# Host-transposed activations with the rms factor applied behind the projections, and a first refill of five ring slots in halves

**Profile.** How to read it: one execution, slowest core, us unless ns; L and a number is a source line. 1 busy time by engine, 2 the same in 40 slices (tenths; PEclk the granted TensorE clock), 3 DMA queues, 4 the chain that set the end, 5 groups by cost and what they waited for, 6 DMA issues and landing times.

```text
span 1174.7 us, 13588 instructions
## 1 busy us (share of the span) xinstructions
PE 1125.1 (96%) x5603; PEld 531.5 (45%) x5603; DVE 389.0 (33%) x719; ACT 275.7 (23%) x430; POOL 67.4 (6%) x88
## 2 busy tenths in 40 slices
PE   8999999999999999999999999999999999999987
PEld 7779988885333333333333333333333333333322
DVE  5767776663322222222222322222212121222212
ACT  6765364342111111111111111111101020111001
POOL 6423400000000000000000000000000000000000
PEclk9999999999999999999999999999999999999999
DMA  7664449987999999999999999999999999999996
GB/s 281 212 228 151 159 148 387 420 329 304 421 432 433 432 430 430 433 434 433 431 428 433 431 432 433 428 428 433 434 434 431 428 433 432 434 425 427 428 426 258
DMA packets 27395, 451.20 MB, mean 384 GB/s; under 512 B 3616, under 2 KB 3744, under 8 KB 7264
## 3 DMA queue, kind: packets, MB, share of 16 engines
q1 hardware_dynamic: 25344, 447.23, 90.4%
q10 hardware_dynamic: 2016, 3.48, 1.0%
HBM read 449.65 MB, written 1.05 MB: 384 GB/s over the span
## 4 chain that ended last, share of the span: by engine, by line
PE 62%; DMA 29%; DVE 4%; issue 1%; ACT 1%; POOL 1%; another core or an unknown queue 1%; DVEq 0%; SPq 0%; ACTq 0%; POOLq 0%
PE aux L1772 25%; DMA ring<-w_up_dram 25%; PE acc L1574 12%; PE aux L1850 11%; DMA ring<-w_down_dram 4%; PE acc L1567 3%; PE aux L1669 3%; PE acc L1755 2%; DVE w_lo L955 1%; PE aux L1679 1%; PE aux L1802 1%; PE aux L1829 1%; POOL rstd L601 1%; DVE pick_w L1237 1%
## 5 line engine op out<-in xcount | busy, mean ns | idle before, releaser
L1772 PE MATMUL aux<-ring,xgT 128*64 128x512 f32 x2048 | 462.5, 601 | 27.0 <-DMA ring<-w_up_dram 25.5
L1772 PEld LDWEIGHTS aux<-ring,xgT 128*64 128x64 f32 x2048 | 149.0, 138 | 313.4 <-issue 265.4
L1850 PE MATMUL aux<-ring,aT 128*64 128x512 f32 x992 | 225.0, 595 | 0.6 <-DMA ring<-w_down_dram 0.6
L1317 DVE TENSOR_SCALAR glu<-aux 128x512 f32<-128x512 f32 x32 | 22.1, 692 | 374.1 <-PE aux L1772 374.1
L1850 PEld LDWEIGHTS aux<-ring,aT 128*64 128x64 f32 x992 | 67.9, 136 | 114.7 <-issue 113.1
L955 DVE TENSOR_TENSOR w_lo<-raw,w_hi 128x1024 fp32r<-128x1024 f32 x80 | 100.8, 1283 | 43.7 <-ACT w_hi L716 43.1
L896 ACT ACTIVATE sig<-glu 128x512 f32<-128x512 f32 x32 | 20.2, 630 | 394.8 <-DVE glu L1317 394.8
L716 ACT ACTIVATE w_hi<-raw 128x1024 fp32r<-128x1024 f32 x80 | 83.5, 1058 | 75.8 <-PE acc L1574 46.5
L905 ACT ACTIVATE y_hi<-aux,slot_w 128x512 fp32r<-128x512 f32 x31 | 21.3, 687 | 246.7 <-PE aux L1850 246.7
L1574 PE MATMUL acc<-w_hi,hT_hi 128*128 128x512 f32 x188 | 74.7, 397 | 1.9 <-DVE hT_lo L967 1.9
L1574 PE MATMUL acc<-w_lo,hT_hi 128*128 128x512 f32 x188 | 73.2, 390 | 0.0
(11 more groups left out here) (325 smaller groups left out, 1029.6 us busy)
## 6 DMA issues: line engine op xcount, KB each, us to landing
ring<-w_up_dram SPq DMA_DIRECT2D x48, 4096.0 KB, 48.2
ring<-w_down_dram SPq DMA_DIRECT2D x24, 4096.0 KB, 45.9
ring<-w_up_dram SPq DMA_DIRECT2D x31, 2048.0 KB, 44.8
raw<-w_front_dram SPq DMA_DIRECT2D x39, 1024.0 KB, 5.1
ring<-w_down_dram SPq DMA_DIRECT2D x13, 2048.0 KB, 12.9
ring<-w_down_dram SPq DMA_DIRECT2D x12, 512.0 KB, 30.7
ring<-w_up_dram SPq DMA_DIRECT2D x2, 1024.0 KB, 4.8
bias_gate<-b_gate_dram ACTq DMA_DIRECT2D x3, 512.0 KB, 6.9
```

Of the source, the lines that this page charges most:

```text
L1317: nc.vector.tensor_scalar(glu[:], bank_glu[:], LIMIT, None, ALU.min).then_inc(glu_ready, 1)
L1772: ins = nc.tensor.matmul(bank[64 * half:64 * half + 64, :], xgT[:, k], w_rows[:, c0 + half * W:c0 + (half + 1) * W], start=(k == 0), stop= ...
L1850: ins = nc.tensor.matmul(bank[64 * half:64 * half + 64, :], turned[:, j, 64 * ff_half:64 * ff_half + 64], w_rows[:, half * W:(half + 1) * ...
```

**Old kernel.**

- measured, median of three: 1177.59 us (1176.6 to 1177.9)
- profiled execution, its own time: 1176.49 us
- span in the profile: 1174.7 us
- PE busy: 1125.1 us (96%)
- DVE busy: 389.0 us (33%)
- ACT busy: 275.7 us (23%)
- moved by DMA: 451.20 MB, mean 384 GB/s

**Computes.**

```python
def rms_norm(x, g, eps):
    y = x * lax.rsqrt(jnp.mean(x * x, axis=-1, keepdims=True) + eps)
    return y * g

h = rms_norm(x, norm1_g, NORM_EPS)
p = h @ w_in                      # fq fk fv f_logit cu cc cb xq g_logit
q, k = rms_norm per head of fq, fk, QK_EPS
log_f = log_sigmoid(f_logit + b_forget)
y_fox = forgetting_attention(q, k, fv, log_f)
y_conv = cb * causal_short_conv(cc * cu, conv_w)
mk, mv = split(rms_norm(mem, mem_norm_g, NORM_EPS) @ w_mem_kv)
y_mem = memory_cross_attention(rms_norm(xq), rms_norm(mk), mv)
gates = sigmoid(g_logit + b_gate)
x1 = x + sum(gates * (branch_i @ w_branch_i)) @ w_out
h2 = rms_norm(x1, norm2_g, NORM_EPS)
# moe: all 32 experts' w_up (1024 x 2048) and w_down (1024 x 1024) are read
out = x1 + sum_e combine[:, e] * (clamped_swiglu(h2 @ w_up[e] + b_up[e]) @ w_down[e] + b_down[e])
```

**Modification.** The host passes x and memory a second time, transposed. These are multiplied by the gain of the norm and split directly, with no rstd; the row-wise rstd is applied to the results of the projections instead: folded into the rstd of the head norms, as a scale in the copies of v, mv and in the gates, by a broadcast row in the convolution, and in the forget logits. The chain square, rstd, scale, transpose before the first product and the jobs `hT` and `mT` go. The forget products take both weight parts in one stationary operand. Of the first refill, slots 0, 1, 2, 4 and 5 are loaded in two halves, each as soon as the products with that half are done.

```diff
@@ constants and jobs
+HALF_SLOTS = [0, 1, 2, 4, 5]
+MT_STEP = 2
-    jobs = [(-1, "hT", g) for g in range(4)]
-    jobs += [(0, "logit_f", 0)]
-    jobs += [(1 + g // 2, "mT", g) for g in range(4)]
+    jobs = [(0, "logit_f", 0)]
...
+    jobs += [(10, "r_rows", 0)]
@@ SyncE
+            xT = xT_d.rearrange("p (k s) -> p k s", k=KD)
+            for h, loaded in ((0, raw_half_loaded), (1, raw_loaded[0])):
+                ks = slice(h * KD // 2, (h + 1) * KD // 2)
+                sp.dma_start(xT_raw[:, ks], xT[:, ks]).then_inc(xT_loaded[h], 16)
+                sp.dma_start(raw[0][:, 2 * h:2 * h + 2], piece_source(0)[:, 2 * h:2 * h + 2]).then_inc(loaded, 16)
+            load_piece(1)
             for t in range(NT):
                 sp.dma_start(x1[:, t], x_d[t * P:(t + 1) * P, :]).then_inc(x_loaded[t], 16)
-
-            for h, loaded in ((0, raw_half_loaded), (1, raw_loaded[0])):
-                sp.dma_start(raw[0][:, 2 * h:2 * h + 2], piece_source(0)[:, 2 * h:2 * h + 2]).then_inc(loaded, 16)
+            load_piece(2)
+            sp.dma_start(memT_raw[:].rearrange("p k s -> p (k s)"), memT_d).then_inc(memT_loaded, 16)
+            load_piece(3)
             for t in range(NT):
-                sp.dma_start(mem_sb[:, t], mem_d[t * P:(t + 1) * P, :]).then_inc(mem_loaded[t], 16)
+                sp.dma_start(mem_tok[:, t], mem_d[t * P:(t + 1) * P, :]).then_inc(mem_loaded[t], 16)
...
-            first_up = w_up[RING // CHUNKS, 0:UP_RUN * P, :].rearrange("(p j) n -> p j n", p=P)
-            first_rows = ring[:, 0].rearrange("p (j n) -> p j n", j=UP_ROWS)
-            sp.wait_ge(row_used, 1)
-            sp.dma_start(first_rows[:, 0], first_up[:, 0]).then_inc(row_loaded, 16)
-            chunk_used(sp, 0)
-            sp.dma_start(first_rows[:, 1], first_up[:, 1]).then_inc(slot_loaded[0], 16)
-            for g in [*range(RING + 1, before), *ups_first[:-ROW_CHUNKS]]:
+            for s in range(CHUNKS):
+                g = RING + s
+                if s not in HALF_SLOTS:
+                    chunk_used(sp, s)
+                    load_next(g)
+                    continue
+                expert, run = g // CHUNKS, s // 2
+                src = w_up[expert, run * UP_RUN * P:(run + 1) * UP_RUN * P, :] if s < UP_CHUNKS else w_down[expert]
+                src = src.rearrange("(p j) n -> p (j n)", p=P)
+                n = slot_bytes // 8
+                at = 2 * n * (s % 2)
+                sp.wait_ge(half_slot_used, HALF_SLOTS.index(s) + 1)
+                sp.dma_start(ring[:, s, 0:n], src[:, at:at + n]).then_inc(half_loaded[s], 16)
+                chunk_used(sp, s)
+                sp.dma_start(ring[:, s, n:2 * n], src[:, at + n:at + 2 * n]).then_inc(slot_loaded[s], 16)
+            for g in [*range(RING + CHUNKS, before), *ups_first[:-ROW_CHUNKS]]:
@@ GpSimd: rstd of x and mem kept as eps-scaled means for the head norms
-            def rstd_of(n, width, count, eps):
+            def rstd_of(n, width, count):
                 pool.wait_ge(ss_ready[n], 1)
+                if n < 2:
...
+                    chained(nc.gpsimd.tensor_scalar(qcols[:, 2 + NT * n:2 + NT * (n + 1)], ms[:, 0:count], QK_EPS, None,
+                                                    ALU.mult))
+                else:
...
+                    chained(nc.gpsimd.tensor_tensor(
+                        means, means, qcols[:, own:own + NT].unsqueeze(2).to_broadcast([P, NT, count // NT]),
+                        ALU.add))
                 nc.gpsimd.tensor_tensor(rstd[:, STAT[n]:STAT[n] + count], ms[:, 0:count], minus_half[:, 0:count],
                                         ALU.pow).then_inc(rstd_ready, 1)
@@ ScalarE
+            def hi_of(raw_T, hi, gains, g, done):
+                for k in (2 * g, 2 * g + 1):
+                    ins = nc.scalar.activation(hi[:, k], raw_T[:, k], ACT.Copy, scale=cols[:, gains + k:gains + k + 1])
+                ins.then_inc(done, 1)
...
+                if kind == "r_rows":
                     act.wait_ge(aux_ready, j + 1)
+                    block_done(act, ("mv",))
+                    nc.scalar.activation(r_row[:], bank[:, 0:SEQ], ACT.Copy)
+                    nc.scalar.activation(r_row_2[:], bank[:, 0:SEQ], ACT.Square).then_inc(free, 1)
...
-                elif kind == "cu":
-                    block_done(act, b)
-                    for i in range(2):
-                        ins = nc.scalar.activation(conv_cu[:, 2 * i:2 * i + 2],
-                                                   banks[i][:].rearrange("p (c s) -> p c s", c=2), ACT.Copy)
...
                 if step == 0:
+                    act.wait_ge(cols_loaded, 16)
                     for h in range(2):
+                        act.wait_ge(xT_loaded[h], 16)
+                        hi_of(xT_raw, hT_hi, C_G1, h * 2, hT_hi_done)
+                        split_hi(0, (0,)) if h == 0 else hi_of(xT_raw, hT_hi, C_G1, 3, hT_hi_done)
+                        hi_of(xT_raw, hT_hi, C_G1, 1, hT_hi_done) if h == 0 else split_hi(0, (1,))
...
                 if step + 1 < NP:
                     split_hi(step + 1)
+                if step == 0:
+                    squares_of(0, x1, x_loaded, (gate, prob))
+                if MT_STEP <= step < MT_STEP + KD // 2:
+                    act.wait_ge(memT_loaded, 16)
+                    hi_of(memT_raw, mT_hi, C_GM, step - MT_STEP, mT_hi_done)
+                if step == MT_STEP + 1:
+                    squares_of(1, mem_tok, mem_loaded, (prob, score))
@@ VectorE
+                if kind == "cu":
...
+                        ins = nc.vector.tensor_tensor(conv_cu[:, 2 * i:2 * i + 2],
+                                                      banks[i][:].rearrange("p (c s) -> p c s", c=2),
+                                                      r_row_2[:].unsqueeze(1).to_broadcast([P, 2, SEQ]), ALU.mult)
...
+                    nc.vector.tensor_tensor(conv_out[:], conv_out[:],
+                                            r_row[:].unsqueeze(1).to_broadcast([P, KB, SEQ]),
+                                            ALU.mult).then_inc(dve_step, 1)
...
-            for t in range(NT):
-                dve.wait_ge(rstd_ready if t else rstd_tile0, 1)
-                nc.vector.tensor_scalar(xs[:, t], x1[:, t], rstd[:, STAT[0] + t:STAT[0] + t + 1], None, ALU.mult).then_inc(xs_ready, 1)
...
+            def lo_of(raw_T, hi, lo, gains, g, hi_ready, done):
+                dve.wait_ge(hi_ready, g + 1)
+                for k in (2 * g, 2 * g + 1):
+                    ins = nc.vector.scalar_tensor_tensor(lo[:, k], raw_T[:, k], cols[:, gains + k:gains + k + 1],
+                                                         plain_f32(hi[:, k]), ALU.mult, ALU.subtract)
+                ins.then_inc(done, 1)
+            dve.wait_ge(cols_loaded, 16)
+            lo_of(xT_raw, hT_hi, hT_lo, C_G1, 0, hT_hi_done, hT_lo_done)
+            split_lo(0, (0,))
+            for g in (1, 2, 3):
+                lo_of(xT_raw, hT_hi, hT_lo, C_G1, g, hT_hi_done, hT_lo_done)
+                if g == 1:
+                    split_lo(0, (1,))
...
+                if MT_STEP <= step < MT_STEP + KD // 2:
+                    lo_of(memT_raw, mT_hi, mT_lo, C_GM, step - MT_STEP, mT_hi_done, mT_lo_done)
@@ TensorE
-                if kind == "mT":
...
+                if kind == "r_rows":
...
+                    for t in range(NT):
+                        ins = nc.tensor.matmul(bank[:, t * P:(t + 1) * P],
+                                               rstd[:, STAT[0] + t:STAT[0] + t + 1].to_broadcast([P, P]), ident[:],
...
                     for k in range(KD):
-                        for c, (a, w) in enumerate(((hT_hi, wf_hi), (hT_lo, wf_hi), (hT_hi, wf_lo))):
-                            ins = nc.tensor.matmul(bank[0:FOX_H, 0:SEQ], w[:, k], a[:, k],
...
+                        for c, a in enumerate((hT_hi, hT_lo)):
+                            ins = nc.tensor.matmul(bank[0:2 * FOX_H, 0:SEQ],
+                                                   wf_parts[:, k].rearrange("p a h -> p (a h)"), a[:, k],
...
-            for t in range(NT):
-                pe.wait_ge(xs_ready, t + 1)
-                for g in range(4):
-                    for k in (2 * g, 2 * g + 1):
-                        ins = nc.tensor.transpose(aux[g][:, (k % 2) * SEQ + t * P:(k % 2) * SEQ + (t + 1) * P],
-                                                  xs[:, t, k * P:(k + 1) * P], ident[:])
...
-                        if rows_apart and c == 0:
-                            pe.wait_ge(row_loaded, 16)
+                        if halves_apart and c in HALF_SLOTS:
+                            pe.wait_ge(half_loaded[c], 16)
...
-                    if first_item and k == 0:
-                        ins.then_inc(row_used, 1)
+                    if first_item and k % UP_ROWS == 0:
+                        ins.then_inc(half_slot_used, 1)
...
+                    elif first_item and j == 1:
+                        ins.then_inc(half_slot_used, 1)
```

(137 more changed lines are left out.)

112 lines of the change are left out of this document (54 added, 58 removed).

**Predicted.** The prediction took TensorE to bound the front and transfers to bound the kernel from about 500 us; -6.0 us for the front and -2.0 us for halved slots summed to -8.0 us, giving 1169.6 us, range 1166.5 to 1173.0.

**Effect.** The edit hardly moved the run time (+0.38%).

The change makes the kernel slower: 1180.88 us (1180.13 to 1182.90) against 1177.01 us, a ratio of 1.0038 with a 95% interval of 1.0030 to 1.0046. The profiled execution took 1181.62 us, its span is 1179.9 us.

The account below looks back on a forecast made before the run.

Parts of the forecast that it names:

- the front: Stage before the expert refill: shorter first-product start, fewer TensorE jobs, less small rstd products, were to give -6.0 us.
- the halved loads: First refill of expert weights: loading slots in halves was to close transfer gaps near slots 0, 1 and 4, -2.0 us.
- what is taken off TensorE's path moves the refill forward by as much: Front stage: TensorE bounds it and never rests long, so time saved there starts the expert refill equally earlier, -6.0 us.
- The start: Before the first product: without square, rstd, scaling, transposition, it starts at about 7.9 us instead of 11.73, -3.8 us.
- The jobs taken off TensorE: Front: sixteen memory transpositions go, some 1.7 us of TensorE, and one of three groups of forget products, about 0.8 us.
- VectorE's passes in the convolution: From the convolution on, VectorE's added work, about 2.6 us, delays weight splits; part of the 1179 us case; slower 0.04.
- doubled loads at the start: Startup: doubled loads hold back pieces 1 to 3; with VectorE's added work the front gives everything back, 1179 us.
- a second loss ahead of slot 4: First refill: the transfers lose some 0.5 us more before slot 4, which the halves were to recover.

**Why the prediction was wrong.**

The prediction said 1169.6 us, 8 us faster, of which 6 us were to come from the front and 2 us from the halved loads. Measured were 1180.88 us against 1177.01 us.

The main cause: the new front, with the rstd (the reciprocal root mean square of a row) applied behind the projections, brought TensorE to the transpositions of k 4.25 us earlier (49.71 against 53.96 us), but the last of them need a PSUM bank that VectorE empties of the forget gate's sums, and VectorE did so 1.8 us later than before (57.35 against 55.57 us). TensorE waited 5.5 us there where it had waited 0.2 us, and the clock fell to 1.2 GHz in the wait (0.50 granted from 56 to 60 us). With VectorE's splits moved into its idle time, and no work removed, the kernel took 1176.15 us, 4.7 us less than the changed kernel; that is most of the 6.2 us that the new front costs beside the halved loads alone (1174.66 us).

Point by point:

- **That what is taken off TensorE's path moves the refill forward by as much: this step failed.** The 6.0 us forecast for the front became a refill that starts 6.3 us later. The step was read from TensorE's rare waits, and they only say that no other engine was much later than TensorE, not by how much it was earlier. At the end of k's transpositions, VectorE was later by 0.2 us already in the kernel before. There the chain scale of q, squares of k, rstd, scale of k, split, eviction was as long as TensorE's own work, so a lead of TensorE alone could only become a wait there. Each engine that TensorE meets must be moved forward with it.
- **That chain also grew.** From the end of q's rstd to the end of the eviction it took 19.4 us before (36.22 to 55.57) and 25.7 us after (31.70 to 57.35), which used up the 4.5 us by which q's rstd came earlier. The forget gate now stands between the norms of q and k: ScalarE idled 2.94 us for it, loaded a table for 1.28 us, and only then split piece 5 and squared k. With its Exp and Ln left out the kernel took 1177.91 us, 3.0 us less. Pairs of memory's splits stand in the same chain (0.89 us on ScalarE, 1.22 us on VectorE ahead of the eviction). By the traces the second is 1.15 us of the 1.8 us by which VectorE was later than before; no timed run moved it alone.
- **The clock was not in the sum.** With extra products filling the wait, the last transpositions of k started as late (57.55 us), the clock stayed at full, and the kernel took 1179.41 us, 1.5 us less. The trace shows where: the 24 products behind the wait took 7.14 us, and 5.47 us before.
- **The start was mis-sized.** The first product was forecast at 7.9 us and came at 9.54 us, 2.2 us earlier than before and not 3.8 us: ScalarE's table load, 1.28 us, starts only when transposed x has landed. With the table loaded ahead of the data it came at 8.70 us, so the rest of the miss, 0.8 us, is not the table's. In the profile of the changed kernel the clock was also at 0.62 and 0.52 from 10 to 14 us, and the first 24 products took 7.37 us where the next took 5.50 us. In the kernel with extra products in the wait, whose start ran at full clock, TensorE only waited longer for the scaled k (1.74 against 0.67 us). The product at 8.70 us, in a kernel with VectorE's splits moved and the convolution's factors left out as well, went with a time of 1176.76 us, against 1176.15 us with the splits alone: k's transpositions start at 51.47 us in both, so nothing of the earlier start got past them.
- **The jobs taken off TensorE were real but worth nothing here.** The transpositions of memory and a third of the forget products are gone from the trace. They are part of the 4.25 us, and so of the wait. The sum also left out a cost: eight small products that turn the forget sums took 1.0 us of TensorE, where two took 0.2 us before.
- **VectorE's passes in the convolution, and doubled loads at the start that hold back pieces 1 to 3,** were named as the strongest danger, at 1179 us. The passes do make TensorE wait 1.2 us near 145 us, but the kernel without them took 1180.69 us, so they are not the main cause. The loads do make ScalarE wait, for 2.96 us at the longest, ahead of piece 3, but TensorE waits for nothing between its first product and k's transpositions. That 1179 us lies near the measured time is thus chance.
- **The halved loads came out as forecast:** 2.0 us in the sum, 2.15 us measured alone (1174.66 against 1176.81 us). The transfers' gap between the first slots closed. Of the 2.0 us, 0.5 us stood for a second loss ahead of slot 4, for which the windows of the kernel before show about 0.3 us (shares of 0.86 to 0.93 from 302 to 305 us). Whether a part comes back later is open: from the refill's first load to the last store the profiles have 890.22 us before, 889.72 us with the halves alone and 888.60 us in the changed kernel.

Of the 6.3 us by which the refill started later in the profile (285.28 against 278.99 us), 2.2 us stand at the end of k's transpositions and 1.7 us more behind the slow products. Between 65 and 96 us some 0.5 us come from a wait for normalised scores (1.3 against 0.8 us) and 0.45 us from the new products of rstd rows; another 1.4 us appear with the wait near 145 us. What stands behind 65 us was read from the traces; of it only the wait near 145 us was taken away in a timed run, where no gain showed at the end.

**What to carry to other kernels.**

An engine that is busy all the time may still be in step with another one: before taking work off it, look for the points where it meets the others, and read how early their results are there, not how long it waits. Work that leaves the front of a chain and reappears in the middle of it, as the forget gate and memory's splits did, lengthens the chain even when the total falls. Splits that don't need the awaited value belong ahead of the wait. A first use that needs a table belongs ahead of the data, though here the earlier start was worth nothing, as it ended in the wait for the scaled k.

**What the runs showed of the hardware.**

- The clock's fall did not follow the length of the pause ahead of the first product. After 1.88 us of it in the changed kernel the clock was at 0.62 and 0.52 in the windows from 10 to 14 us; after 1.87 us in the kernel before, which had transposed x until then, it stayed at full; and so it did after 3.02 us in the kernel with extra products at 52 us, whose start is that of the changed kernel. The runs don't settle what tells these apart.
- GpSimd and VectorE slow each other. The rstd of k, 16 columns, took 2.93 us on GpSimd while VectorE idled. With VectorE's splits moved beside it, the timeline of GpSimd shows 3.79 us:

```profile
46.21 3.79 POOL L642 TENSOR_TENSOR rstd<-ms,minus_half 128x16 f32<-128x16 f32 x1
```

Two splits of VectorE, 2.35 us with GpSimd idle and 2.39 us beside this rstd, took 3.72 us beside GpSimd's conversions of the bias rows. The Trainium skill, "GPSIMD Engine Reference", section "1. Specifications", says that GpSimd's SBUF interfaces are shared with VectorE, with contention for VectorE instructions with two SBUF inputs, and the splits have two; the trace agrees, with 0.86 us more for the rstd and 1.33 us more for the splits beside the conversions. So filling VectorE's wait gave less than its idle time promised: the scaling of k started at 50.03 us in place of 48.95 us.
